# Casting weight loads in rows of 4 KB, gate sums one block ahead in the last tile, and a new order of the first transfers

**Trace summary.** The page is one execution under the profiler, slowest core; times in us unless marked ns, Lnnn a source line. Parts: engine busy times, 40 slices in busy tenths (PEclk is TensorE's granted clock), DMA queues, the critical chain, the costliest instruction groups (busy, mean ns, idle before and its releaser), DMA issues.

```text
span 3190.4 us, 54881 instructions; the slowest of 8 cores (3166.3 to 3190.4 us)
## 1 busy us (share of the span) xinstructions
PE 3107.7 (97%) x16993; PEld 1494.8 (47%) x16993; DVE 1825.6 (57%) x2941; ACT 1593.1 (50%) x3441; POOL 703.4 (22%) x814
## 2 busy tenths in 40 slices
PE   7888899999999999999999999999999999999997
PEld 3444444545444454544445444454444445444453
DVE  4445455665655656556665655656556665655654
ACT  5435446355453654536455453654536455453652
POOL 1222122131222212222131222212222131222213
PEclk9999999999999999999999999999999999999999
DMA  9996887857575655657557575665657557585652
GB/s 194 191 181 175 187 198 231 202 180 216 160 233 166 188 190 165 218 158 232 168 165 218 161 227 163 193 190 169 210 171 228 170 167 206 167 228 165 189 159 92
DMA packets 306186, 596.04 MB, mean 187 GB/s; under 512 B 229744, under 2 KB 230000, under 8 KB 249328
## 3 DMA queue, kind: packets, MB, share of 16 engines
q1 hardware_dynamic: 295968, 534.07, 55.0%
q0 software_dynamic: 9936, 58.46, 11.5%
HBM read 535.58 MB, written 60.82 MB: 187 GB/s over the span
## 4 chain that ended last, share of the span: by engine, by line
PE 90%; DMA 8%; issue 1%; DVE 1%; ACT 0%; POOL 0%; SPq 0%; POOLq 0%; DVEq 0%; ACTq 0%
PE ps_PB L287 51%; PE ps_PB L299 33%; DMA s_wslot<-wblk 5%; PE ps_PB L451 2%; DMA wsc<-s_wslot 1%; PE ps_PB L384 1%; PE ps_PB L374 1%; PE ps_PB L358 1%; PE ps_PB L376 1%; DMA s_hT<-s_hx 1%; DMA s_wslot<-wsc 0%; PE ps_PB L306 0%; DMA s_X<-x 0%; PE ps_PB L340 0%; PE ps_PB L342 0%
## 5 line engine op out<-in xcount | busy, mean ns | idle before, releaser
L287 PE MATMUL ps_PB<-s_hT,s_wslot 128*128 128x512 bf16 x6144 | 1368.1, 379 | 6.5 <-DMA s_wslot<-wblk 5.4
L287 PEld LDWEIGHTS ps_PB<-s_hT,s_wslot 128*128 128x128 bf16 x6144 | 591.6, 98 | 688.1 <-issue 9.7
L299 PE MATMUL ps_PB<-s_wslot,s_hT 128*128 128x512 bf16 x3072 | 692.1, 381 | 18.8 <-DMA s_wslot<-wblk 16.8
L299 PEld LDWEIGHTS ps_PB<-s_wslot,s_hT 128*128 128x128 bf16 x3072 | 296.7, 98 | 361.9 <-issue 25.6
L686 ACT ACTIVATE s_A<-ps_PB 128x512 f32<-128x512 f32 x128 | 76.4, 597 | 525.5 <-PE ps_PB L287 524.4
L1172 POOL TENSOR_TENSOR s_stat<-s_stat,s_neghalf 128x1 f32<-128x1 f32 (+2 forms) x275 | 270.4, 983 | 45.4 <-POOL s_stat L1220 13.3
L911 DVE TENSOR_TENSOR s_Am<-ps_PB,s_trim 128x512 bf16<-128x512 f32 x128 | 82.5, 686 | 327.0 <-PE ps_PB L342 327.0
L299 PE MATMUL ps_PB<-s_wslot,s_vx 128*128 128x512 bf16 x1024 | 244.4, 382 | 9.4 <-DMA s_wslot<-wblk 7.8
L299 PE MATMUL ps_PB<-s_wslot,s_gz 128*128 128x512 bf16 x1024 | 225.7, 381 | 10.4 <-DMA s_wslot<-wblk 8.3
L287 PE MATMUL ps_PB<-s_gz,s_wslot 128*128 128x512 bf16 x1024 | 224.3, 379 | 0.0
L287 PE MATMUL ps_PB<-s_A,s_wslot 128*128 128x512 bf16 x1024 | 224.0, 379 | 0.0
(11 more groups left out here) (108 smaller groups left out, 3824.2 us busy)
## 6 DMA issues: line engine op xcount, KB each, us to landing
s_wslot<-wsc SPq DMA_DIRECT2D x365, 1024.0 KB, 5.5
s_wslot<-wblk POOLq DMA_DIRECT2D x51, 1024.0 KB, 17.1
s_X<-x SPq DMA_DIRECT2D x64, 512.0 KB, 9.2
y<-s_X SPq DMA_DIRECT2D x64, 512.0 KB, 9.2
wsc<-s_wslot SPq DMA_DIRECT2D x26, 1024.0 KB, 13.7
s_pT<-p POOLq DMA_DIRECT2D x16, 256.0 KB, 8.7
s_hT<-s_hx SPq DMA_TRANSPOSE x52, 4.3
s_vx<-s_hx SPq DMA_TRANSPOSE x52, 5.2
```

What stands on the lines that cost most here:

```text
L287: m = pe.matmul(PB[b][:, :], w[:, kc, cb * 128:(cb + 1) * 128], rhs[:, kc, :], start=kc == 0, stop=kc == 7)
L299: m = pe.matmul(PB[b][:, :], lhs[:, kc, tb * 128:(tb + 1) * 128], w[:, kc, :], start=kc == 0, stop=kc == 7)
```

**Timings so far.**

| what | value |
|---|---|
| median of 3 runs | 3199.85 us (3193.43 to 3562.09) |
| the profiled execution's own time | 3191.95 us |
| its span, slowest core | 3190.4 us (cores 3166.3 to 3190.4) |
| granted TensorE clock, mean of each core | 0.991 to 0.994 |
| TensorE (PE) busy | 3107.7 us, 97% |
| VectorE, ScalarE, GpSimd busy | 57%, 50%, 22% |
| casting loads `s_wslot<-wblk` | 51, 17.1 us from issue to landing (median) |
| loads from scratch `s_wslot<-wsc` | 365, 5.5 us |
| stores to scratch `wsc<-s_wslot` | 26, 13.7 us |

**Computes.**

```
h = rms_norm(x, g_pre);  proj = h @ w_in            # 1024 -> 9216: u v z_a q f inp z_b a_a a_b
y_a = (gmlp(gelu(u), gelu(v)) * silu(z_a)) @ w_branch_a
o   = hgrn2_chunked(silu(q), 1 - forget, log(forget), inp)
y_b = (rms_norm(o) * silu(z_b)) @ w_branch_b
merged = sigmoid(a_a) * y_a + sigmoid(a_b) * y_b
x = x + rms_norm(merged @ w_out, g_post)            # called WO below
e = p @ w_ple                                        # PL
gate = sigmoid(x @ w_ple_gate + b_ple_gate)          # WG
x = x + rms_norm(e * gate, g_ple)
```

**Patch.** The float32 weights are laid out in DRAM as 4 chunks of 128 x 1024 for each block, so that a casting load has 512 rows of 4 KB in the place of 128 rows of 16 KB; the slot is filled as before. At the start, the casting loads wait for the third token block of x, two of them are then issued at once, and the identity is loaded ahead of g_pre. In the last pass, VectorE adds the bias to WG of a block ahead of the product of the block before (`last_gate`, `last_product`), with a second pair of buffers for it in KF, and forms y of block tb-1 behind the product of block tb. In passes 1 to 15 the GpSimd call for the casts that follow WG stands between the sums of y of blocks 1 and 2.

```diff
--- before.py
+++ after.py
@@ -43,7 +43,7 @@
 
     x_d = din("x", [ntok, D])
     p_d = din("p", [NT, 128, 2 * TT])
-    wblk_d = din("wblk", [NBLK, 128, 8 * 512])
+    wblk_d = din("wblk", [NBLK, 4, 128, 2 * 512])
     wp_d = din("wp", [128, 2 * D])
     vecF_d = din("vecF", [128, 24])
     bs_d = din("bs_b", [128, 512])
@@ -120,6 +120,7 @@
     x1T = vx[:, :].rearrange("p (a b) -> p a b", a=8)
     QF4 = QF[:, :, :].rearrange("p j (c t) -> p j c t", c=NB)
     eg = [A[:, tb * D:(tb + 1) * D] for tb in range(NB)]
+    late_gate = KF[:, 0:2, :, :].rearrange("p c j t -> p (c j t)").bitcast(F32)
     KF4 = KF[:, :, :, :].rearrange("p c j t -> p j c t")
 
     cmr = grow[:, 0:32].rearrange("p (j c) -> p j c", j=8)
@@ -143,6 +144,9 @@
 
     def n_dma_x1(g):
         return 16 * (g - DMA_TILE + 2)
+
+    def gate(tb, half):
+        return tmp[half][:, :] if tb % 2 == 0 else late_gate[:, half * 512:(half + 1) * 512]
 
     def by_chunk(ap):
         return ap.rearrange("p (c t) -> p c t", c=NB)
@@ -727,8 +731,8 @@
                     if tb < NB:
                         for half in range(2):
                             evac_done(("WG", g - 1, tb, half))
-                            act.activation(out=tmp[half][:, :], in_=tmp[half][:, :], func=AF.Tanh,
-                                           scale=0.5).then_inc(s_gt, 1)
+                            gt = tmp[half][:, :] if new else gate(tb, half)
+                            act.activation(out=gt, in_=gt, func=AF.Tanh, scale=0.5).then_inc(s_gt, 1)
                     if tb == 0 and new:
                         ev_x1(g - 1, 3)
                         last_decays(g)
@@ -851,6 +855,28 @@
             dve.tensor_tensor(out=X[g % 2][:, tb, :], in0=X[g % 2][:, tb, :], in1=wk[tb % 2][:, :],
                               op=ALU.add).then_inc(s_x1, 1)
 
+        def last_gate(g, tb):
+            for half in range(2):
+                b = full(("WG", g, tb, half))
+                if tb == 0 and half == 0:
+                    dve.wait_ge(s_mg, 8 * (g + 1))
+                if tb >= 2:
+                    evac_done(("PL", g, tb - 2, half))
+                dve.tensor_tensor(out=gate(tb, half), in0=PB[b][:, :], in1=bg_b[:, half * 512:(half + 1) * 512],
+                                  op=ALU.add).then_inc(s_evac[b], 1)
+
+        def last_product(g, tb):
+            for half in range(2):
+                b = full(("PL", g, tb, half))
+                dve.wait_ge(s_gt, 8 * g + 2 * tb + half + 1)
+                if half == 0 and tb == 0:
+                    dve.wait_ge(s_x1, 4 * (g + 1))
+                if half == 0 and tb >= 2:
+                    dve.wait_ge(s_gm, tb - 1)
+                    dve.wait_ge(s_egsq, 4 * g + tb - 1)
+                dve.scalar_tensor_tensor(out=wk[tb % 2][:, half * 512:(half + 1) * 512], in0=gate(tb, half), scalar=1.0,
+                                         in1=PB[b][:, :], op0=ALU.add, op1=ALU.mult).then_inc(s_evac[b], 1)
+
         def last_sum(g, tb):
             dve.wait_ge(s_gm, tb + 1)
             dve.wait_ge(s_wgr, 4 * g + tb + 1)
@@ -1049,8 +1075,8 @@
                 if not old:
                     keys(g, 3)
             if old:
-                for tb in range(NB + 1):
-                    if new and tb == 1:
+                for tb in range(NB + 1 if new else 0):
+                    if tb == 1:
                         keys(g, 3)
                     if tb < NB:
                         for half in range(2):
@@ -1064,8 +1090,6 @@
                             m = dve.tensor_tensor(out=tmp[half][:, :], in0=PB[b][:, :],
                                                   in1=bg_b[:, half * 512:(half + 1) * 512], op=ALU.add)
                             m.then_inc(s_evac[b], 1)
-                        if not new and tb > 0:
-                            last_sum(g - 1, tb - 1)
                         for half in range(2):
                             sl = slice(half * 512, (half + 1) * 512)
                             b = full(("PL", g - 1, tb, half))
@@ -1073,27 +1097,32 @@
                             if half == 0:
                                 if tb == 0:
                                     dve.wait_ge(s_x1, 4 * g)
-                                if tb >= 2 and new:
+                                if tb >= 2:
                                     dve.wait_ge(s_y, 4 * (g - 1) + tb - 1)
-                                if tb >= 2 and not new:
-                                    dve.wait_ge(s_gm, tb - 1)
-                                    dve.wait_ge(s_egsq, 4 * (g - 1) + tb - 1)
                             dve.scalar_tensor_tensor(out=wk[tb % 2][:, sl], in0=tmp[half][:, :], scalar=1.0,
                                                      in1=PB[b][:, :], op0=ALU.add, op1=ALU.mult).then_inc(s_evac[b], 1)
-                    if not new and tb == NB - 1:
-                        evac_done(("PL", g - 1, tb, 0))
-                        evac_done(("PL", g - 1, tb, 1))
-                        dve.tensor_tensor(out=eg[tb], in0=wk[tb % 2][:, :], in1=gple_b[:, :],
-                                          op=ALU.mult).then_inc(s_gm, 1)
-                    if not new and tb == NB:
-                        last_sum(g - 1, tb - 1)
-                    if new and tb > 0:
+                    if tb > 0:
                         k = 4 * (g - 1) + tb - 1
                         dve.wait_ge(s_wgr, k + 1)
                         dve.scalar_tensor_tensor(out=wk[(tb - 1) % 2][:, :], in0=wk[(tb - 1) % 2][:, :],
                                                  scalar=st_wg(tb - 1, 2), in1=gple_b[:, :], op0=ALU.mult,
                                                  op1=ALU.mult).then_inc(s_eg2, 1)
             if not new:
+                last_gate(g - 1, 0)
+                last_gate(g - 1, 1)
+                last_product(g - 1, 0)
+                for tb in range(1, NB):
+                    if tb + 1 < NB:
+                        last_gate(g - 1, tb + 1)
+                    last_product(g - 1, tb)
+                    if tb + 1 < NB:
+                        last_sum(g - 1, tb - 1)
+                last_sum(g - 1, NB - 2)
+                evac_done(("PL", g - 1, NB - 1, 0))
+                evac_done(("PL", g - 1, NB - 1, 1))
+                dve.tensor_tensor(out=eg[NB - 1], in0=wk[(NB - 1) % 2][:, :], in1=gple_b[:, :],
+                                  op=ALU.mult).then_inc(s_gm, 1)
+                last_sum(g - 1, NB - 1)
                 continue
             for p in range(4):
                 evac_done(("Q", g, 2 * p))
@@ -1177,8 +1206,8 @@
                 pool.wait_ge(s_full[b], n)
                 if n_stored(i - NSLOT) > 0:
                     pool.wait_ge(d_ws[i % NSLOT], 16 * n_stored(i - NSLOT))
-            pool.dma_start(out=wslot[i % NSLOT][:, :, :].rearrange("p a b -> p (a b)"),
-                           in_=wblk_d[stream[i]]).then_inc(d_wc[i % NSLOT], 16)
+            pool.dma_start(out=wslot[i % NSLOT][:, :, :].rearrange("p (c a) b -> p c (a b)", c=4),
+                           in_=wblk_d[stream[i]].rearrange("c p f -> p c f")).then_inc(d_wc[i % NSLOT], 16)
 
         def casts_after(g, blk, halves=(0, 1)):
             if blk in stream[slot_start(g):slot_start(g + 1)]:
@@ -1224,15 +1253,16 @@
                 pool.wait_ge(s_on, k - 1)
             rsqrt(st_o(c, 2), st_o(c, 1), 8).then_inc(s_or, 1)
 
-        cast_load(0)
         pool.wait_ge(s_cD, 3)
         first_x_rsqrt(0)
+        pool.wait_ge(d_x[0][2], 16)
+        cast_load(0)
+        cast_load(1)
         first_x_rsqrt(1)
-        cast_load(1)
         first_x_rsqrt(2)
         first_x_rsqrt(3)
-        cast_load(2)
-        cast_load(3)
+        for i in range(2, NSLOT):
+            cast_load(i)
         for g in range(NT + 1):
             new, old, nxt = g < NT, g > 0, g + 1 < NT
             if not old:
@@ -1266,9 +1296,10 @@
                     pool.wait_ge(s_eg2, k + 1)
                     pool.tensor_tensor(out=X[(g - 1) % 2][:, tb, :], in0=X[(g - 1) % 2][:, tb, :], in1=wk[tb % 2][:, :],
                                        op=ALU.add).then_inc(s_y, 1)
+                    if tb == 1:
+                        casts_after(g, BLK_WG)
                 if new:
                     load_p(g)
-                casts_after(g, BLK_WG)
             else:
                 casts_after(g, BLK_INP, (3,))
             if not new:
@@ -1363,8 +1394,8 @@
                 sp.dma_start_transpose(out=obT[:, :, c * 128:(c + 1) * 128], in_=szb[:, c, :]).then_inc(d_oT[c], 16)
 
         sp.dma_start(out=X[0][:, 0, :], in_=x_d[0:128, :]).then_inc(d_x[0][0], 16)
+        sp.dma_start(out=ident[:, :], in_=ident_d).then_inc(d_a, 16)
         sp.dma_start(out=gpre_b[:, :], in_=gpre_d).then_inc(d_a, 16)
-        sp.dma_start(out=ident[:, :], in_=ident_d).then_inc(d_a, 16)
         for tb in range(1, NB):
             sp.dma_start(out=X[0][:, tb, :], in_=x_d[tb * 128:(tb + 1) * 128, :]).then_inc(d_x[0][tb], 16)
```

(2 more changed lines are left out.)

**Forecast.** The prediction took DMA engines to bound the first 400 us and TensorE the kernel from tile 0's second half. 3199.85 - 6 (row sharing) - 2 (start) - 2.7 (last tile) = 3189 us, range 3172 to 3205.

**Outcome.** Run time went up by 0.84%.

| | before | after |
|---|---|---|
| device time, median | 3202.26 us | 3225.7 us |
| ratio of the comparable executions | | 1.0084, 95% interval 1.0064 to 1.0105 |
| profiled execution, its slowest core | 3191.95 us, span 3190.4 | 3227.37 us, span 3225.8 |
| TensorE busy, slowest core | 3107.7 us, 97% | 3112.8 us, 96% |
| TensorE idle in the first 700 us, mean of 8 cores | 54.5 us | 86.6 us |

A forecast was written before the change was run, and what follows sets the result against it.

The forecast's parts named there:

- What bounds the kernel: DMA engines bound the first 400 us, TensorE waiting 38.3 us for casting loads; from tile 0's second half TensorE is the bound.
- I take the transfer to cost by bytes and not by rows: Casting loads: rates of 19 and 22 GB/s read lie close, so four times the rows change busy time little.
- Smaller rows should share the engines more evenly: Casting loads beside stores and x: half a microsecond gained at each of the 12 waits, 6 us.
- Start order: At the start: x lands sooner, the first cast starts some 10 us later, engines full either way; 2 us gained.
- Casts between the sums of y: Moving these casts moves nothing, since the blocks concerned are already read from scratch by then.
- Gate sums ahead: Last tile: VectorE passes follow more densely, the last sum ends near 3183.1 and not 3185.85 us; 2.7 us gained.
- The slower side: Tiles 0 to 2: fixed row price makes casts a quarter dearer, adding about 50 us, 3250; over 2% slower given 0.03.

**Why the prediction was wrong.**

The prediction was 3189 us, between 3172 and 3205, and a gain of some 11 us; the kernel took 3225.7 us, 27 us more than before by the ratio. The main cause is the casting loads' rows of 4 KB: put alone into the kernel before they cost 33.3 us, and the whole change with rows of 16 KB is 4.9 us faster than before.

- **What bounds the kernel: right in the main.** The prediction said that the DMA engines bound the first 400 us, that TensorE waits there for casting loads, and that the rest is TensorE's own work. TensorE's idle time in the first 700 us grew from 54.5 to 86.6 us in the mean of the cores, and the part ended by casting loads from 30.5 to 66.6 us; between 700 and 3100 us nothing moved. But the engines were full only at first: on core 4 of the kernel before they were 94 to 98% busy up to 200 us and about 80% from 200 to 400 us. That points, for the later stretch, to the time from a slot coming free to its load landing, and not to the engines' throughput alone.
- **The step that failed: "I take the transfer to cost by bytes and not by rows".** It rested on the two queues' average rates, 19 GB/s read on the casting queue and 22 GB/s on the other. These are averages over packets of many sizes, each stretched by its neighbours, and their closeness says nothing of what a shorter packet costs. The packets themselves do: a casting packet took at least 172 ns for 4 KB read, 322 for 8 KB and 624 for 16 KB, that is about 22 ns for each packet and 150 ns for each 4 KB. Four in the place of one are 64 ns more for 16 KB; with 8 such rows on each of 16 engines in each of 51 loads this makes 51 x 8 x 64 ns = 26 us, an estimate. The casting queue's packets in the first 700 us indeed rose from 341.0 to 362.5 us for each engine, mean of 8 cores. That this time passes to TensorE one for one was not measured by itself.
- **The second half of that step: "Smaller rows should share the engines more evenly", 6 us of gain at 12 waits.** The sign was wrong: the waits for casting loads grew by 36 us. The stores write rows of 8 KB on the other queue. With the cast's rows cut to 4 KB, casts landed in 23.7 us where they had taken 18.0, and stores in 11.3 where they had taken 16.6 (core 1, first 130 us). Evenness was not missing; the casts had the larger share of the engines' time (77% on core 1 in the kernel before, where the other queue had 21%) and needed it. Stores in rows of 2 KB beside casts of 4 KB took 8 to 10 us of the loss back, though such stores are themselves dearer. The Trainium skill, "DMA: Bandwidth & Descriptors", section "Queues, rings and completion order", says that an engine takes turns between its queues and drains a whole packet, typically 9 to 17 descriptors, before it switches. If a shorter row makes such a turn shorter, which no trace here shows, the queue with the shorter rows gets less of the engine; the landings above agree with that. The page "DMA: Bandwidth & Descriptors" of the Trainium skill, section "Why small descriptors are slow (HBM only)", names a fixed overhead of some three cycles for each packet. The 22 ns worked out here, at rows of 4 to 16 KB, agree with a fixed price in kind; their size was not traced to that overhead.
- **The main cause, shown by running the parts alone.** Rows of 4 KB alone in the kernel before raised the mean span of a die's four cores from 3183.3 to 3216.6 us, by 33.3 us. The whole change but with rows of 16 KB brought it to 3178.4 us, 4.9 us under before. Rows of 8 KB with the other parts cost 8.1 us. What stays open is the exact split between the price of a row and the share of the engines. With stores in rows of 2 KB, the kernels with casting rows of 4 and 16 KB lie only 20.5 - 13.9 = 7 us apart, while with stores of 8 KB it is 33, so the two terms do not simply add. Nor was it tried whether the shorter rows cost where they are read, in DRAM, or where they are written, in the slot.
- **Start order: 2 us forecast, 0.5 measured, which is within the scatter.** The first rows came 4 us sooner and the casting loads lost as much again, which fits the forecast's reason that the engines are full either way at that time.
- **Casts between the sums of y: no effect, as said.** The blocks that this call could load are already read from scratch in passes 1 to 15, so it issues nothing at either place.
- **Gate sums ahead: 2.7 us forecast, 2.3 measured.** From the resumed matmuls behind the last merge to the end of the last sum it took 44.06 us and not 46.35. GpSimd's product with g_ple took up to 3.27 us where it took 2.36 before; why was not tried. Of the 4.9 us that the parts other than the rows won together, these 2.3 are accounted for and some 2 are not.
- **The slower side.** The prediction did name a fixed price for a row as the strongest way to a slower time, with a cast a quarter dearer and 50 us. A fixed price for a row was part of what happened. It was a tenth at the shortest packet (688 for 624 ns) and 6% in all packets of the queue (362.5 for 341.0 us), and 33 us came of it together with the share of the engines, which this rival did not hold. The range, which ended at 3205 us, left it no room.

**What to carry to other kernels.**

Where compute waits for DMA, the length of a row is part of the cost even at 4 to 16 KB: take the length of single packets at each row size, not a queue's GB/s, which mixes sizes and neighbours. Before cutting rows, look at what else is on the engines at that time: here the shorter rows handed engine time to the other queue, and whether this helps depends on which transfer the compute engines wait for. And a large loss and small gains can hide in one change: here the same change with the old rows is 5 us faster than before.

**What was not expected of the hardware.**

- A casting load of 512 rows kept GpSimd 747 ns at its issue, one of 256 rows 719 and one of 128 rows 543 ns; four times the rows cost some 38% more there, not four times.
- The fastest casting load of core 0 took 7.9 us with rows of 16 KB and 8.0 with rows of 4 KB, while the medians there are 15.6 and 18.3 us: the fastest load there is hardly slower, which suggests that most of the longer landing arises where loads and stores meet.
- Making only the stores' rows shorter, 2 KB for 8 KB, beside casts of 16 KB cost 19 us, though casts landed sooner. TensorE does not wait for a store, but the slot of the next cast does: GpSimd waited up to 20.8 us at a time for one, after 12.4 (core 4).
